# RWKV recurrence of a decoder step: the triangular inverse in 64-column blocks, and the heads of a pair alternating

## What was changed

The level work on full tiles is cut to the two diagonal 64x64 blocks: `TI`, `TP`, `ML` have 64 columns a head, both blocks one above the other on the partitions, and each product of a level is two 64x64x64 matmuls, rows 0 to 63 and rows 64 to 127, one after the other. Level 0's transposes become matmuls with the identity. Level 6 is one 64x64x64 product per head for the corner block and one update. DVE adds a group in one instruction of 512 columns; at level 6 it copies the diagonal blocks and the corner into a full 128x128 matrix per head, `full`, whose lower left block is set to zero once, and which `solved` reads. POOL's product becomes two instructions, one a block, and is formed for levels 0 to 5 only. In `pairwise`, `carried`, `outputs_of` and `state_of` the two heads of a pair alternate from product to product; `pairwise` waits for the masks of both heads of the pair before. `level` has one mask fewer, and a 64-column identity `eye64` is reduced from `ident`. The diff, with the views' sizes, the counters and DVE's constants left out:

```diff
-        TI = [view(TI0 + h * 256, 2, 128) for h in range(H)]
-        TIg = [view(TI0 + g * 1024, 4, 2, 128) for g in range(2)]
-        TP = [view(TI0 + 2048 + g * 512, 4, 128) for g in range(2)]
-        ML = [view(TI0 + 3072 + g * 512, 4, 128) for g in range(2)]
+        TI = view(TI0, H, 2, 64)
+        full = view(TI0 + 1024, H, 128)
+        TP = [view(TI0 + 2048 + g * 512, 4, 64) for g in range(2)]
+        ML = [view(TI0 + 3072 + g * 512, 4, 64) for g in range(2)]
+        eye64 = lf_tmp
...
+        def halves(i):
+            return [slice(0, 64), slice(64, 128)][0:tile_rows(i) // 64]
...
-                        pool.tensor_tensor(ML[g][0:T, :, 0:T], AT[i % 2][0:T, 4 * g:4 * g + 4, 0:T],
-                                           level[0:T, m, 0:T].unsqueeze(1).broadcast_to([T, 4, T]), ALU.mult).then_inc(ml_done, 1)
+                        for sl in halves(i):
+                            ins = pool.tensor_tensor(ML[g][sl], AT[i % 2][sl, 4 * g:4 * g + 4, sl],
+                                                     level[sl, m, sl].unsqueeze(1).broadcast_to([64, 4, 64]), ALU.mult)
+                        ins.then_inc(ml_done, 1)
...
-                        act.activation(TP[g][0:T, :, 0:T], psum[0:T, 4 + g, :].rearrange("s (h t) -> s h t", h=4)[:, :, 0:T],
-                                       ACT.Copy).then_inc(p_out, 1)
+                        sl = slice(64 if m == 6 else 0, T)
+                        act.activation(TP[g][sl], psum[sl, 4 + g, 0:256].rearrange("s (h t) -> s h t", h=4), ACT.Copy).then_inc(p_out, 1)
...
+            then(dve.tensor_reduce(eye64, ident.rearrange("p (e j) -> p j e", e=2), AX.X, ALU.add))
...
             def level_added(i, m, g):
-                T = tile_rows(i)
+                T, heads = tile_rows(i), slice(4 * g, 4 * g + 4)
                 if m == 0:
                     dve.wait_ge(p_ps, lv(i, 0, g))
-                    idb = ident[0:T, 0:T].unsqueeze(1).broadcast_to([T, 4, T])
-                    dve.tensor_tensor(TIg[g][0:T, :, 0, 0:T],
-                                      psum[0:T, 4 + g, :].rearrange("s (h t) -> s h t", h=4)[:, :, 0:T], idb, ALU.add)
-                    done(dve.tensor_tensor(TIg[g][0:T, :, 1, 0:T], ML[g][0:T, :, 0:T], idb, ALU.add), t_add)
+                    idb = eye64[0:T].unsqueeze(1).broadcast_to([T, 4, 64])
+                    dve.tensor_tensor(TI[0:T, heads, 0, :], psum[0:T, 4 + g, 0:256].rearrange("s (h t) -> s h t", h=4), idb, ALU.add)
+                    done(dve.tensor_tensor(TI[0:T, heads, 1, :], ML[g][0:T], idb, ALU.add), t_add)
                     return
+                if m == 6:
+                    dve.wait_ge(p_ps, lv(i, 6, g))
+                    for sl in halves(i):
+                        dve.tensor_copy(full[sl, heads, sl], TI[sl, heads, 1, :])
                 dve.wait_ge(dt_ps, lvp(i, m, g))
-                if m < levels(i) - 1:
-                    for k in range(2):
-                        dst = TIg[g][0:T, 2 * k:2 * k + 2, :, 0:T]
-                        src = psum[0:T, (6, 0)[g] + k, :].rearrange("s (h a t) -> s h a t", h=2, a=2)[:, :, :, 0:T]
-                        ins = dve.tensor_tensor(dst, dst, src, ALU.add)
+                if m == 6:
+                    ins = dve.tensor_copy(full[0:64, heads, 64:128], psum[0:64, (6, 0)[g], 0:256].rearrange("s (h t) -> s h t", h=4))
+                elif m < levels(i) - 1:
+                    dst = TI[0:T, heads].rearrange("s h a t -> s (h a t)")
+                    ins = dve.tensor_tensor(dst, dst, psum[0:T, (6, 0)[g], :], ALU.add)
                 else:
-                    dst = TIg[g][0:T, :, 1, 0:T]
-                    ins = dve.tensor_tensor(dst, dst, psum[0:T, (6, 0)[g], :].rearrange("s (h t) -> s h t", h=4)[:, :, 0:T],
-                                            ALU.add)
+                    dst = TI[0:T, heads, 1, :]
+                    ins = dve.tensor_tensor(dst, dst, psum[0:T, (6, 0)[g], 0:256].rearrange("s (h t) -> s h t", h=4), ALU.add)
                 done(ins, t_add)
...
+            dve.memset(full[64:128, :, 0:64], 0.0)
...
             def pairwise(i, heads):
                 T = tile_rows(i)
                 cols = slice(128 * i, 128 * i + T)
-                for h in heads:
-                    p, sl = h // 2, slice(64 * (h % 2), 64 * (h % 2) + 64)
-                    if h == 0:
+                for p in range(heads[0] // 2, heads[-1] // 2 + 1):
+                    if p == 0:
                         pe.wait_ge(tm_out, 4 * i + 4)
                         if i > 0:
                             pe.wait_ge(r_out, i)
-                    if h >= 2:
-                        pe.wait_ge(at_out, 8 * i + h - 1)
+                    else:
+                        pe.wait_ge(at_out, 8 * i + 2 * p)
                     for k, (a, b) in enumerate(((AA, KK), (AA, rho), (khat, KK), (khat, rho))):
-                        ins = pe.matmul(psum[0:T, 2 + h % 2, 128 * k:128 * k + T], a[sl, p, cols], b[sl, p, cols],
-                                        start=True, stop=True)
-                    ins.then_inc(at_ps, 1)
+                        for e, sl in enumerate((slice(0, 64), slice(64, 128))):
+                            ins = pe.matmul(psum[0:T, 2 + e, 128 * k:128 * k + T], a[sl, p, cols], b[sl, p, cols],
+                                            start=True, stop=True)
+                            if k == 3:
+                                ins.then_inc(at_ps, 1)
...
             def level_products(i, m, g):
-                T = tile_rows(i)
-                pe.wait_ge(ml_done, lv(i, m, g))
+                pe.wait_ge(ml_done, lvm(i, min(m, 5), g))
                 if m > 0:
                     pe.wait_ge(t_add, lv(i, m - 1, g))
                 for k in range(4):
-                    dst = psum[0:T, 4 + g, 128 * k:128 * k + T]
-                    if m == 0:
-                        ins = pe.transpose(dst, ML[g][0:T, k, 0:T], ident[0:T, 0:T])
+                    c = slice(64 * k, 64 * k + 64)
+                    if m == 6:
+                        ins = pe.matmul(psum[64:128, 4 + g, c], AT[i % 2][0:64, 4 * g + k, 64:128], TI[0:64, 4 * g + k, 0, :],
+                                        start=True, stop=True)
+                        continue
+                    for sl in halves(i):
+                        ins = pe.matmul(psum[sl, 4 + g, c], ML[g][sl, k, :], TI[sl, 4 * g + k, 0, :] if m else ident[sl, sl],
+                                        start=True, stop=True)
+                ins.then_inc(p_ps, 1)
+
+            def level_updates(i, m, g):
+                pe.wait_ge(p_out, lvp(i, m, g))
+                bank = (6, 0)[g]
+                for k in range(4):
+                    Tt = TI[:, 4 * g + k, 1, :]
+                    if m == 6:
+                        ins = pe.matmul(psum[0:64, bank, 64 * k:64 * k + 64], TP[g][64:128, k, :], Tt[64:128], start=True, stop=True)
+                    elif m < levels(i) - 1:
+                        for sl in halves(i):
+                            pe.matmul(psum[sl, bank, 128 * k:128 * k + 64], Tt[sl], TP[g][sl, k, :], start=True, stop=True)
+                        for sl in halves(i):
+                            ins = pe.matmul(psum[sl, bank, 128 * k + 64:128 * k + 128], TP[g][sl, k, :], Tt[sl], start=True, stop=True)
                     else:
-                        ins = pe.matmul(dst, ML[g][0:T, k, 0:T], TI[4 * g + k][0:T, 0, 0:T], start=True, stop=True)
-                ins.then_inc(p_ps, 1)
-
-            def level_updates(i, m, g):
-                T = tile_rows(i)
-                pe.wait_ge(p_out, lvp(i, m, g))
-                for k in range(4):
-                    T0, Tt = TI[4 * g + k][0:T, 0, 0:T], TI[4 * g + k][0:T, 1, 0:T]
-                    b0 = (6, 0)[g]
-                    if m < levels(i) - 1:
-                        o0 = 256 * (k % 2)
-                        pe.matmul(psum[0:T, b0 + k // 2, o0:o0 + T], Tt, TP[g][0:T, k, 0:T], start=True, stop=True)
-                        ins = pe.matmul(psum[0:T, b0 + k // 2, o0 + 128:o0 + 128 + T], TP[g][0:T, k, 0:T], Tt,
-                                        start=True, stop=True)
-                    else:
-                        ins = pe.matmul(psum[0:T, b0, 128 * k:128 * k + T], TP[g][0:T, k, 0:T], Tt, start=True, stop=True)
+                        ins = pe.matmul(psum[0:64, bank, 64 * k:64 * k + 64], TP[g][0:64, k, :], Tt[0:64], start=True, stop=True)
                 ins.then_inc(dt_ps, 1)
...
             def carried(i):
                 pe.wait_ge(s0_ready, i + 1)
                 if i + 1 < NTT:
                     pe.wait_ge(tm_out, 4 * i + 8)
-                for h in range(H):
-                    p, sl = h // 2, slice(64 * (h % 2), 64 * (h % 2) + 64)
-                    dst = psum[:, 2 + h % 2, 64 * p:64 * p + 64]
-                    pe.matmul(dst, KK[sl, p, cols], S0[sl, p, :], start=True, stop=False)
```

(36 more changed lines are left out.)

13 lines of the change are left out of this document (7 added, 6 removed).

## The computation

```python
def step(S, inp):
    r_t, w_t, k_t, v_t, kk_t, a_t = inp
    sa = jnp.einsum('bhij,bhj->bhi', S, -kk_t)
    S = S * w_t[:, :, None, :] + sa[..., None] * (kk_t * a_t)[:, :, None, :] + v_t[..., None] * k_t[:, :, None, :]
    return S, jnp.einsum('bhij,bhj->bhi', S, r_t)
```

## The kernel as it stood

| what | value |
|---|---|
| time, median of 3 runs | 2263.89 us (2260.98 to 2267.39) |
| profiled execution | 2258.55 us, its span 2256.9 us |
| mean granted TensorE clock | 0.889 of full speed |
| busy, share of the span | PE 86%, PEld 59%, DVE 30%, ACT 18%, POOL 15% |
| recurrence (tile 0's levels to tile 4's end) | 406.5 to 700.0 us |

### One profiled run, no edit

The page is one execution under the profiler, slowest core; times in us unless marked ns, Lnnn a source line. Parts: engine busy times, 40 slices in busy tenths (PEclk is TensorE's granted clock), DMA queues, the critical chain, the costliest instruction groups (busy, mean ns, idle before and its releaser), DMA issues.

```text
span 2256.9 us, 30795 instructions
## 1 busy us (share of the span) xinstructions
PE 1938.2 (86%) x11117; PEld 1324.2 (59%) x11117; DVE 687.5 (30%) x1295; ACT 404.9 (18%) x913; POOL 329.6 (15%) x505
## 2 busy tenths in 40 slices
PE   4899986999998668899879999688999999999930
PEld 0677531888787245555467764556766666666620
DVE  3320047334231543444400102462111111111138
ACT  1110043111110212333400000310111111111110
POOL 3000000222220020033300000000222222222210
PEclk9899977799785658999989999696999999999975
DMA  9012145000000140499850212102999999999965
GB/s 306 28 38 85 37 162 187 1 1 1 1 20 1 63 159 19 130 319 327 294 206 2 74 44 82 66 38 70 395 386 388 385 382 390 388 388 382 378 240 179
DMA packets 124176, 397.35 MB, mean 176 GB/s; under 512 B 29730, under 2 KB 31780, under 8 KB 102313
## 3 DMA queue, kind: packets, MB, share of 16 engines
q1 hardware_dynamic: 98794, 333.52, 39.2%
q0 software_dynamic: 25280, 62.46, 8.0%
HBM read 382.16 MB, written 36.54 MB: 186 GB/s over the span
## 4 chain that ended last, share of the span: by engine, by line
PE 71%; DVE 11%; DMA 10%; ACT 3%; issue 3%; SPq 1%; POOL 0%; ACTq 0%; DVEq 0%; POOLq 0%
PE psum L2333 10%; PE psum L2218 8%; PE psum L1759 8%; DMA arena<-in_w_exp_up 8%; PE psum L2230 3%; PE psum L2338 3%; PE psum L2363 2%; PE psum L2107 2%; PE psum L1896 2%; PE psum L1885 2%; PE psum L1897 2%; DVE arena L1682 2%; PE psum L1871 2%; PE psum L2161 2%; PE psum L1779 2%
## 5 line engine op out<-in xcount | busy, mean ns | idle before, releaser
L2333 PE MATMUL psum<-arena 128*128 128x256 f32 x1024 | 231.7, 383 | 7.6 <-DMA arena<-in_w_exp_up 6.2
L2333 PEld LDWEIGHTS psum<-arena 128*128 128x128 f32 x1024 | 192.6, 190 | 58.7 <-issue 30.3
L2218 PE MATMUL psum<-arena 128*128 128x288 f32 x768 | 191.6, 412 | 15.2 <-DMA arena<-in_w_in 11.0
L1759 PE MATMUL psum<-arena 128*128 128x292 f32 (+1 forms) x736 | 183.6, 411 | 0.3 <-ACT arena L776 0.3
L2218 PEld LDWEIGHTS psum<-arena 128*128 128x128 f32 x768 | 148.0, 193 | 58.6 <-issue 15.8
L1759 PEld LDWEIGHTS psum<-arena 128*128 128x128 f32 (+1 forms) x736 | 136.8, 186 | 46.9 <-issue 5.5
L658 POOL TENSOR_TENSOR arena<-arena 128x512 f32<-128x512 f32 (+1 forms) x62 | 75.2, 1222 | 577.6 <-DVE arena L1269 389.9
L1643 DVE TENSOR_TENSOR arena<-arena,psum 128x256 f32<-128x256 f32 x64 | 22.8, 357 | 331.7 <-ACT arena L1054 331.7
L2338 PE MATMUL psum<-arena 128*64 128x256 f32 x1024 | 117.7, 379 | 1.3 <-ACT arena L1047 0.8
L2363 PE MATMUL psum<-arena 128*128 128x512 f32 x256 | 115.2, 592 | 0.0
L2338 PEld LDWEIGHTS psum<-arena 128*64 128x64 f32 x1024 | 84.1, 134 | 44.0 <-issue 22.2
(11 more groups left out here) (472 smaller groups left out, 2795.2 us busy)
## 6 DMA issues: line engine op xcount, KB each, us to landing
arena<-in_w_exp_gate SPq DMA_DIRECT2D x64, 1024.0 KB, 7.9
arena<-in_w_exp_up SPq DMA_DIRECT2D x64, 1024.0 KB, 11.5
arena<-in_w_exp_down SPq DMA_DIRECT2D x64, 1024.0 KB, 11.7
arena<-in_cache_v POOLq DMA_DIRECT2D x128, 256.0 KB, 5.3
arena<-in_cache_k SPq DMA_DIRECT2D x128, 256.0 KB, 5.2
arena<-in_w_ada SPq DMA_DIRECT2D x12, 2048.0 KB, 22.9
arena<-in_w_in SPq DMA_DIRECT2D x10, 2048.0 KB, 8.8
arena<-ykD SPq DMA_DIRECT2D x4, 3072.0 KB, 11.3
```

The costliest lines, as they stand in the source:

```text
L1759: ins = pe.matmul(psum[0:M, banks[k], 0:NCOL // 2], w[:, c, :], hT[:, c, NCOL // 2 * k:NCOL // 2 * (k + 1)], start=(c == 0), stop=(c == DC ...
L2218: ins = pe.matmul(psum[:, b0 + half, 0:NT // 2], w[:, a, col], src[:, a, NT // 2 * half:NT // 2 * (half + 1)], start=(a == 0), stop=(a == ...
L2333: ins = pe.matmul(psum[:, 2, EFF * k:EFF * k + EFF], hgT[0][:, c, :], wgu[0][:, k, c, :], start=(c == 0), stop=(c == DC - 1))
```

## Expected

The recurrence was taken as bound by TensorE (PE), not memory. Terms of -59 (three steady tiles), -16 (tile 0), -6 (tile 4) and -8 (clock) summed to -89 us, giving 2175 us, range 2150 to 2218.

## On the chip

Run time went down by 4.2%.

| | before | after |
|---|---|---|
| median of 4 runs, us | 2262.43 (2259.27 to 2267.39) | 2167.60 (2164.25 to 2172.46) |
| profiled execution, us (its span) | 2258.55 (2256.9) | 2167.02 (2165.3) |
| recurrence, from tile 0's level 0 to tile 4's end, us | 406.5 to 700.0 | 407.1 to 608.9 |
| behind it, us | 1556.9 | 1556.4 |

The ratio is 0.9581, with a 95% interval of 0.9554 to 0.9607: faster by 94.8 us. The forecast was 2175, with a range of 2150 to 2218. Between the profiled executions 91.5 us are missing, and the recurrence alone is shorter by 293.5 - 201.8 = 91.7. What lies ahead of it and behind it has kept its length, so everything is to be read inside these 202 us.

A forecast was written before the change was run, and what follows sets the result against it.

The forecast's parts named there:

- A pass of a pair at 0.029 us: Alternating 64x64 blocks: 0.029 us a pass at the high clock; levels 1 to 5 save 12.7 us a steady tile.
- the lone add of 0.69: DVE's adds in a level: one of 512 columns, 0.69 us for 1.29, saving 0.2 us a steady tile.
- the other end: Alternating 64x64 blocks: 0.058 us a pass at the high clock if they do not overlap.
- Rival (1): Levels and outputs_of: diagonal blocks writing one PSUM bank don't overlap, -3.6 us a steady tile, 2250 us; 5%.
- carried: Carried's head pairs: 0.95 us a pair for 1.46, saving 2.0 us a steady tile.
- outputs_of: Outputs_of with both heads side by side: about 1.03 us a pair, saving 3.4 us a steady tile.
- pairwise: Pairwise: alternating heads save 2.9 us, stalls of about 0.6 and 0.5 cost 1.1; net -1.8 a steady tile.
- The tail behind level 6: DVE's masks and copies from last pairwise to solved: 3.5 us where now 3.0; level 6 nets -0.35.
- POOL: POOL's mask product: two instructions, 1.44 us for 1.28, still hidden; the wait after level 0's transposes shrinks, -0.5 a tile.
- The clock: TensorE's clock across the recurrence: same number of falls with less work in them, costing 20 us for 28, -8.
- (2): Clock stays low through the recurrence: only tile 4 and a little gain, -10 us, 2254 us; 8%.
- (3): Clock is low for about half of the recurrence: -50 us, 2214 us; 14%.

The follow-up runs named there:

- blocks_in_turn: Changed kernel with level products and updates ordered as all heads of block 0, then all of block 1; 2241.02 us, ratio 0.9873.
- both: Changed kernel with DVE's diagonal copies moved ahead of the last masks and two buffers for POOL's mask products; 2148.34 us, ratio 0.9502.
- tail_filled: Changed kernel with 12 unused 128x128x128 matmuls between level 6's updates and solved's wait; 2159.78 us, ratio 0.9527.
- heads_in_turn: Changed kernel with the old head order in pairwise, carried, outputs_of and state_of, compact levels kept; 2228.14 us, ratio 0.9828.
- outputs_in_turn: Changed kernel with the old head order in outputs_of alone; 2208.72 us, ratio 0.9759.
- masks_ahead: Changed kernel with two buffers for POOL's mask products, so POOL can run up to two levels ahead; 2162.05 us, ratio 0.9564.
- both_act_filled: Changed kernel, copies moved early, two mask buffers, ACT copying the corner, unused matmuls before solved and level 1's products; 2139.64 us, ratio 0.9455.

## Afterwards

### Why the prediction was right, and where it was not

The direction, the place and the sum held: 89 us forecast, 94.8 measured, and in the profiled executions all of it in the recurrence. Taken by its steps:

- **A pass of a pair at 0.029 us** held exactly, and so did the lone add of 0.69; blocks_in_turn measured the other end at 0.058.
- **Rival (1), one bank, no overlap**, fell. The rule of the Trainium skill, TensorEngine Tiling (Array Packing), Gotcha 1: PSUM Pressure, read as it stands, forbids two row tiles in one bank at once. Here two diagonal blocks write one bank at 0.029 us a pass where one block alone takes 0.058. The measurement decides: for blocks that differ in rows and columns both, the rule didn't hold.
- **carried** at 0.95 a pair measured 0.96. **outputs_of** at 1.03 measured 0.95. In all of the recurrence these two are shorter by 9.5 and 19.7 us. **pairwise** got 8.0, its stalls 0.37 and 0.38 us where 0.6 and 0.5 stood.
- **The tail behind level 6** was mis-sized: 4.0 us for 3.5. The 0.3 a copy that the sum had holds only for SBUF copies clear of POOL: one of the four took 0.75 beside it, and the two out of PSUM take 0.42 each.
- **POOL** costs what was said, 2 x 0.73, and as forecast it is never named before products past level 1. But that wait was to shrink by 0.5 us a tile, and all in all it did not: 11.1 us before, 10.9 after. It is the second largest of the stretch (the total before, then tile 2 after, timeline):
```profile
PE psum L1885 <- POOL arena L658: 11.1, 9, 2.4
...
502.38 1.12 PE L1899 MATMUL psum<-arena 64*64 64x64 f32 x16 [1.74 <-POOL arena L665]
...
503.95 1.12 PE L1899 MATMUL psum<-arena 64*64 64x64 f32 x16 [0.46 <-POOL arena L665]
```
- **The clock is the step that failed.** The forecast took "the same number of falls with less work in them", behind carried and behind level 0's wait: 20 us of cost for 28. In fact the clock no longer falls behind carried. The window of tile 1's carried, beside the earlier trace rows:
```profile
475.80:479.60 3.80, 3.80 (x36) 3.29 (x32) 0.00 (x0) 0.44 (x2) 2.62 (x4) 1.00 0.02 4
```
It has 36 records in 3.8 us where there were 28 in 4.8. The clock now falls in the tail of level 6, whose idleness of TensorE is 2.86 us, and stays low through solved, level 0, level 1's products and half of outputs_of, some 13.5 us in each of tiles 1 to 4. In tiles 0 to 2 the low time grew from 29.2 to 40.0 us, so the -8 wasn't earned there: a steady tile, 43.6 us by the sum at the high clock and forecast at about 46, measured 47.6. At the high clock this tile would take about 44.0 us, an estimate: solved 1.8 for 3.6 as in the kernel before, outputs_of 3.8 for 5.3 as in `both`, the products of the first two levels 5.8 for 6.2 as in tail_filled. So the sum at the high clock was right to about half a us, and the clock cost this tile 3.7 us, where the forecast left it 2.4.
- **What made up for it** lay in tiles 3 and 4. Their low time fell from 52.4 to 27.1 us, because interleaved outputs_of brings the clock back and the old order doesn't. The forecast read that stretch as a place where the work gets shorter; it had no term for its raising the clock. Tile 3 gained 28.1 us where the sum had some 20 and its part of the clock term, and tile 4 8.6 where it had 6.
- **The split between the halves** went wrong by this. By the terms, the levels were 12.65 a tile in four tiles, 51 us, alternation 31, clock 8. Alone, the levels bring 37 and the alternation 53. The functions of heads_in_turn agree: the levels' own time is 54 us shorter than before, but outputs_of takes 11 more and solved and turned 8 more, so that the recurrence is 36 us shorter.

So the total was right in part by luck: two errors in the clock term cancelled. Rivals (2) and (3), low throughout or for half of the time, were nearer to the mark than their distance in us suggests: with the compact levels but the old outputs_of, the clock is 0.77 in a steady tile and low for half of the recurrence (119 of 238 us), and the time 2208.72 is close to (3)'s 2214.

Two things stay open. Which tile the clock falls in is not told by the instructions alone: tiles 1 and 2 of blocks_in_turn have the same ones, and took 56.9 us at 0.85 and 65.2 at 0.69; in `both` they stood at 1.00 and 0.88. And beside POOL only one copy of a pair was slow; why the other was not, with POOL at work for part of it, no run tells.

### What to carry to other kernels

Small matmuls on different blocks of the array overlapped here only as neighbours in the queue; make the innermost loop run over the blocks, since the order alone was worth 73 of 95 us. Price the granted clock stretch by stretch: ask which idleness of TensorE makes it fall and which work behind it is dense enough to raise it, because halving TensorE's work leaves the helper engines' tails in the open (here 2.86 us of DVE and 1.74 of POOL a tile; the clock fell in the first, and in the second once the first was filled). Such tails are shortened first by moving what doesn't depend on the last product ahead of it, and only then filled.

### What the runs showed of the hardware

- Two diagonal 64x64 blocks that write one PSUM bank run side by side without loss: 0.029 us a pass for 0.058 at the high clock.
- A TensorE that is busy all the time doesn't by itself get the high clock. In outputs_in_turn it was busy for 8.50 of 8.50 us at 0.50; the same matmuls in pairs brought the level back within outputs_of.
- DVE's copies from SBUF to SBUF slow down beside POOL: the same pair of 64x256 took 0.61 us in the changed kernel and 1.11 in masks_ahead, where POOL ran beside it; one copy of the pair took 0.79 for 0.29. Copies out of PSUM kept their 0.42 us.
- A fill of unused matmuls in TensorE's waits is a gain where it keeps the clock: 8 us by the medians in tail_filled (12 by the ratios), and both_act_filled has three tiles at 1.00 that were 0.86, 0.85 and 0.69 in the changed kernel.
